# A hybrid diffusion trunk on eight cores: a plan of its own for the first attention stage, Hyena projections as guests inside the convolution blocks, and another order in the MLP

**Trace summary.** One profiled execution on the slowest core, in us unless ns is written; L12 is line 12 of the kernel. 1 busy time (PEld: TensorE's weight loads), 2 busy tenths in 40 slices (PEclk: granted clock), 3 DMA queues, 4 the chain that ended last, 5 costly groups with the idle time before them and its releaser, 6 DMA issues.

```text
span 3596.1 us, 50687 instructions; the slowest of 8 cores (3568.8 to 3596.1 us)
## 1 busy us (share of the span) xinstructions
PE 3152.9 (88%) x18244; PEld 1493.3 (42%) x18244; DVE 1773.6 (49%) x3014; ACT 1285.2 (36%) x1954; POOL 305.6 (8%) x399
## 2 busy tenths in 40 slices
PE   8996687668999989989997688899997898989997
PEld 2432344443444433344443222344443554644443
DVE  5552554445444433445345654453354656575338
ACT  4443234563122525641123568640232112124030
POOL 0000000000000100000000000000001332410000
PEclk9998899889999999999998899999998999999999
DMA  8868231006563775455645231184632111226131
GB/s 208 147 129 159 52 59 24 13 1 99 90 94 62 144 118 88 86 92 94 92 73 99 36 48 24 14 133 66 107 73 61 42 31 35 61 46 117 24 60 70
DMA packets 246648, 276.19 MB, mean 77 GB/s; under 512 B 14850, under 2 KB 224291, under 8 KB 246404
## 3 DMA queue, kind: packets, MB, share of 16 engines
q0 software_dynamic: 183600, 195.47, 35.8%
q1 hardware_dynamic: 62804, 77.48, 7.5%
HBM read 437.91 MB, written 26.28 MB: 129 GB/s over the span
## 4 chain that ended last, share of the span: by engine, by line
PE 71%; DVE 9%; ACT 8%; issue 6%; DMA 5%; SPq 0%; DVEq 0%; POOL 0%; ACTq 0%; POOLq 0%
PE psall L778 19%; PE psall L794 18%; PE psall L581 4%; PE psall L1999 4%; ACT PT L2343 4%; PE psall L1351 3%; PE psall L1033 3%; PE psall L1374 3%; PE psall L2092 2%; PE psall L1986 2%; PE psall L2133 2%; PE psall L1014 2%; PE psall L2151 2%; DMA tab<-na_tab 1%; ACT hT L609 1%
## 5 line engine op out<-in xcount | busy, mean ns | idle before, releaser
L778 PE MATMUL psall<-hT,ring 128*128 128x512 bf16 x3072 | 672.9, 381 | 28.4 <-ACT hT L609 28.4
L794 PE MATMUL psall<-ring,uT 128*128 128x512 bf16 x3072 | 668.3, 379 | 0.1
L2343 ACT ACTIVATE PT<-psall 128x1024 bf16<-128x1024 f32 (+4 forms) x480 | 457.5, 1012 | 220.8 <-PE psall L2092 133.8
L830 ACT ACTIVATE r<-psall 128x512 f32<-128x512 f32 x384 | 229.4, 600 | 764.7 <-PE psall L778 637.8
L778 PEld LDWEIGHTS psall<-hT,ring 128*128 128x128 bf16 x3072 | 300.8, 98 | 392.3 <-issue 37.2
L794 PEld LDWEIGHTS psall<-ring,uT 128*128 128x128 bf16 x3072 | 298.6, 98 | 361.5 <-issue 4.5
L664 DVE TENSOR_TENSOR psall<-psall,gate_bc 128x512 f32<-128x512 f32 x288 | 195.3, 694 | 455.2 <-PE psall L794 384.0
L872 DVE TENSOR_TENSOR uT<-r 128x512 bf16<-128x512 f32 x352 | 238.8, 690 | 361.5 <-ACT r L830 361.5
L1999 PE MATMUL psall<-ring,hT 128*128 128x512 bf16 x1056 | 267.3, 406 | 34.9 <-DVE rtB L2493 18.2
L2092 PE MATMUL psall<-qT,kT 64*128 64x512 bf16 (+4 forms) x896 | 175.8, 389 | 31.3 <-ACT PT L2343 24.2
L1585 DVE TENSOR_TENSOR t<-psall,Ht 128x512 f32<-128x512 f32 x192 | 122.6, 685 | 107.5 <-PE psall L1351 77.6
(11 more groups left out here) (216 smaller groups left out, 3864.9 us busy)
## 6 DMA issues: line engine op xcount, KB each, us to landing
ring<-mlp_w POOLq DMA_DIRECT2D x64, 1024.0 KB, 11.4
ring<-ada_w POOLq DMA_DIRECT2D x36, 1024.0 KB, 11.7
ring<-da_w_qkv POOLq DMA_DIRECT2D x14, 1024.0 KB, 14.1
ring<-na_w_qkv POOLq DMA_DIRECT2D x14, 1024.0 KB, 14.2
ada_ring<-ada_w POOLq DMA_DIRECT2D x12, 1024.0 KB, 12.5
tab<-na_tab POOLq DMA_DIRECT2D x16, 768.0 KB, 8.3
Ht<-Hscr SPq DMA_DIRECT2D x96, 128.0 KB
Hscr<-hst SPq DMA_DIRECT2D x80, 128.0 KB
```

What stands on the lines that cost most here:

```text
L778: m = pe.matmul(k.ps[:, b, :], lhsT=slot[:, kc, mb * 128:(mb + 1) * 128], rhs=k.hT[:, kc, tb * 512:(tb + 1) * 512], start=(kc == 0), stop= ...
L794: m = pe.matmul(k.ps[:, b, :], lhsT=k.uT[:, kq * 8 + kc, t * 128:(t + 1) * 128], rhs=slot[:, kc, :], start=(kq == 0 and kc == 0), stop=(kq ...
L830: act.activation(k.r32[:, r % 4, :], k.ps[:, b, :], AF.Relu).then_inc(*k.act_did.up("r", i, r))
L2343: act.activation(a.PT[:, pt_slot(run, n), :, 0:width], k.ps[:, p:p + 2, 0:width], AF.Exp, scale=0.125).then_inc(*k.act_did.up("P", i, run, n))
```

**Starting point.**

| | us |
|---|---|
| median of 3 runs | 3628.89 (3617.76 to 3993.29) |
| the profiled execution's own time | 3597.09 |
| span of the slowest core, the one shown | 3596.1 |
| spans of all 8 cores | 3568.8 to 3596.1 |
| TensorE busy in the span | 3152.9 (88%) |
| VectorE / ScalarE / GpSimd busy | 1773.6 / 1285.2 / 305.6 |
| mean granted TensorE clock, by core | 0.942 to 0.945 |

**Computes.**

```
for i in range(4):                       # D_MODEL 1024, D_FF 4096
    h = modulate(x, shift, scale)        # from silu(c) @ ada_w[i]
    mix = (diff_attention, neighbourhood_attention, grouped_query_attention, hyena)[i](h)
    x = layer_norm(alpha * x + gate * mix)
    h = modulate(x, shift2, scale2)
    x = layer_norm(alpha * x + gate2 * (relu(h @ w1) ** 2 @ w2))

# hyena, the context sequences and the latent sequence each by themselves
z, g1, g2 = split(conv3(h @ w_in), 3)    # a centred convolution of width 3 over the tokens
for o, g in ((0, g1), (1, g2)):
    z = g * (idft(dft(z) * H[o]))        # a long convolution for each channel
out = z @ w_o

# differential attention: 8 heads, two softmaxes each
q, k, v = split(h @ w_qkv, 3)            # latent q and k get a 2-D rotary
o = softmax(q1 k1) v - lam * softmax(q2 k2) v
out = (rms_norm(o, g) * (1 - lam_init)) @ w_o    # context k and v are outputs too
```

**Patch.** Four parts. (1) Differential attention gets a plan of its own: a token product and its transposes become two steps that stand apart ("pt" and "turn"), projections are spread singly over the ten pieces of a head step, a head's outputs are transposed three and four pieces into the next step, and SyncE issues the rotary tables at the first context piece and the gate and norm rows at the ninth, where all four loads came ahead of the stage. (2) In Hyena the four units of the contexts come among the first five of a block, with one latent unit in their middle, and seven latent ones follow. Banks 6 and 7 are then free after unit 4 (counted from 0), and projections ("guests") go there, up to four steps to a block: after units 5, 7, 8 and 10; the staging tile `v32` is handed out in four parts of 512 columns. The output product of tiles 0 and 1, with gate and add, moves into the last block. (3) In the first half of each MLP, four products more, over the contexts' and the first latent block, come ahead of the first that needs `hT` block 2. (4) The norm's last pass on tiles 0 to 3 moves from the end of the first and the last mixer into the MLP behind it.

```diff
 def mlp_order(i, half):
 
-    order = [("u", 0, 0), ("u", 0, 1), ("tr",), ("u", 0, 2), ("u", 1, 0), ("u", 1, 1), ("u", 1, 2), ("ada", 0),
-             ("u", 2, 0), ("u", 2, 1), ("u", 2, 2), ("ada", 1), ("u", 3, 0), ("u", 3, 1), ("u", 3, 2)]
+    if half == 0:
+        order = [("u", 0, 0), ("u", 0, 1), ("tr",), ("u", 1, 0), ("u", 1, 1), ("u", 0, 2), ("u", 1, 2), ("ada", 0)]
+    else:
+        order = [("u", 0, 0), ("u", 0, 1), ("u", 0, 2), ("u", 1, 0), ("u", 1, 1), ("u", 1, 2), ("ada", 0)]
+    order += [("u", 2, 0), ("u", 2, 1), ("u", 2, 2), ("ada", 1), ("u", 3, 0), ("u", 3, 1), ("u", 3, 2)]
     return [o for o in order if (o[0] != "ada" or i < DEPTH - 1) and (o[0] != "tr" or half == 0)]
...
                 if half == 0 and c > 0 and tb == 0:
-                    for t in ((4,), (6, 8), (10,))[c - 1]:
+                    for t in (((0, 4), (2, 6), (8, 10)) if i in (0, 3) else ((4,), (6, 8), (10,)))[c - 1]:
                         vec_affine(k, hs_in, (t, t + 1))
...
-UNITS = (("l", 0), (0, 0), ("l", 1), (1, 0), ("l", 2), (0, 1), ("l", 3), (1, 1), ("l", 4), ("l", 5), ("l", 6), ("l", 7))
+UNITS = ((0, 0), (1, 0), ("l", 0), (0, 1), (1, 1), ("l", 1), ("l", 2), ("l", 3), ("l", 4), ("l", 5), ("l", 6), ("l", 7))
+HY_BLOCKS = ((0, 0), (0, 1), (1, 0), (1, 1), (0, 2), (0, 3), (1, 2), (1, 3))
+GUESTS = {
+    (0, 0): ((0, 0, (2,), "l"), (0, 0, (3,), "l"), (1, 0, (2,), "l"), (1, 0, (3,), "l")),
+    (0, 1): ((2, 0, (0, 1), "c"), (2, 0, (0,), "l"), (2, 0, (1,), "l"), (0, 1, (0, 1), "c")),
...
 def hy_plan():
 
 
-    def chunks(part, d, which):
-        return [("in", part, d, ch, side) for ch in which for side in ("c", "l")]
-
-    order = [(0, 0), (0, 1), (1, 0), (1, 1), (0, 2), (0, 3), (1, 2), (1, 3)]
-    after = dict(zip(order, order[1:]))
-
-    def block(o, cb):
-        out = [("zt", o, cb, g) for g in range(3)] if (o, cb) == (0, 0) else []
-        out += [("F", o, cb, 0), ("F", o, cb, 1)]
-        for u in range(12):
-            if u + 2 < 12:
-                out.append(("F", o, cb, u + 2))
-            out.append(("I", o, cb, u))
-            if u == 8:
-                out.append(("E", o, cb, "c"))
-            if u >= 10 and (o, cb) in after:
-                out += [("zt",) + after[o, cb] + (g,) for g in ((0, 1) if u == 10 else (2,))]
-        out.append(("E", o, cb, "l"))
-        return out
-
-    plan = [("in", 0, 0, ch, "c") for ch in range(4)] + [("carry",)] + [("in", 0, 0, ch, "l") for ch in range(4)]
-    plan += chunks(1, 0, (0, 1, 2, 3))
-    for d in range(2):
-        plan += block(0, 2 * d) + [("aff", 4 * d)] + chunks(2, d, (0, 1)) + block(0, 2 * d + 1) + [("aff", 4 * d + 2)] + chunks(2, d, (2, 3))
-        plan += block(1, 2 * d) + ([("aff", 8)] + chunks(0, 1, (0, 1, 2, 3)) if d == 0 else [])
-        plan += block(1, 2 * d + 1) + ([("aff", 10)] + chunks(1, 1, (0, 1, 2, 3)) if d == 0 else [])
+
+    def steps(op, guest):
+        part, d, chs, side = guest
+        return [(op, part, d, ch, side) for ch in chs]
+
+    def guest(o, cb, n, *between):
+        if (o, cb) not in GUESTS:
+            return list(between)
+        g = GUESTS[o, cb][n]
+        return steps("in", g) + steps("mid", g) + list(between) + steps("fin", g) + steps("end", g)
+
+    def tokens(o, cb, g):
+        return [("zt", o, cb, g), ("ztok", o, cb, g)]
+
+    plan = [("in", 0, 0, ch, "c") for ch in range(4)] + [("in", 1, 0, ch, "c") for ch in range(2)]
+    plan += [("mid", 0, 0, ch, "c") for ch in range(4)] + [("fin", 0, 0, ch, "c") for ch in range(2)]
+    plan += [("tr", 0), ("tr", 1), ("tr", 2), ("tr", 3), ("hT", 0), ("hT", 1)]
+    plan += [("fin", 0, 0, ch, "c") for ch in (2, 3)] + [("end", 0, 0, ch, "c") for ch in range(4)]
+    plan += [("mid", 1, 0, 0, "c"), ("fin", 1, 0, 0, "c"), ("hT", 2), ("hT", 3), ("end", 1, 0, 0, "c"), ("mid", 1, 0, 1, "c"), ("fin", 1, 0, 1, "c"), ("end", 1, 0, 1, "c")]
+    plan += [("in", 1, 0, 2, "c"), ("mid", 1, 0, 2, "c"), ("in", 1, 0, 3, "c"), ("mid", 1, 0, 3, "c")]
+    plan += [("fin", 1, 0, 2, "c"), ("end", 1, 0, 2, "c"), ("fin", 1, 0, 3, "c"), ("end", 1, 0, 3, "c")]
+    for part, ch in ((0, 0), (0, 1), (1, 0), (1, 1)):
+        plan += [(op, part, 0, ch, "l") for op in ("in", "mid", "fin", "end")]
+    for g in range(3):
+        plan += tokens(0, 0, g)
+    plan += [("F", 0, 0, 0), ("F", 0, 0, 1)]
+    for n, (o, cb) in enumerate(HY_BLOCKS):
+        for u in range(9):
+            plan += [("F", o, cb, u + 2)]
+            if u == 8 and (o, cb) in GUESTS and n > 0 and n < 7:
+                plan += [("aff", 2 * n - 2), ("aff", 2 * n - 1)]
+            plan += [("I", o, cb, u)]
+            if u == 4:
+                plan += [("E", o, cb, "c")]
+            if u in (5, 7):
+                plan += guest(o, cb, (u - 5) // 2)
+        last = n == len(HY_BLOCKS) - 1
+        after = None if last else HY_BLOCKS[n + 1]
+        if last:
+            plan += [("out", 0), ("og", 0)]
+        plan += guest(o, cb, 2) + [("F", o, cb, 11), ("I", o, cb, 9)]
+        if last:
+            plan += [("I", o, cb, 10), ("out", 1), ("og", 1), ("I", o, cb, 11), ("E", o, cb, "l")]
+        else:
+            plan += tokens(*after, 0) + tokens(*after, 1) + [("I", o, cb, 10)] + guest(o, cb, 3, *tokens(*after, 2))
+            plan += [("F", *after, 0), ("I", o, cb, 11), ("E", o, cb, "l"), ("F", *after, 1)]
     return plan
...
-def in_banks(k, part, d, ch, side):
-
-    n = k.in_seq.setdefault((part, d, ch, side), None)
-    if side == "c":
-        return k.banks.take((4, 5), "in", part, d, ch, side, 0)
-    p = ((6, 7), (0, 1), (2, 3))[k.pair_turn % 3]
-    k.pair_turn += 1
-    k.banks.take((p[0],), "in", part, d, ch, side, 0)
-    k.banks.take((p[1],), "in", part, d, ch, side, 1)
-    return p[0]
+def hy_in_bank(part, d, ch, side):
+
+    early = {(0, 0, "c"): 4, (0, 1, "c"): 5, (0, 2, "c"): 0, (0, 3, "c"): 1, (1, 0, "c"): 6, (1, 1, "c"): 7, (1, 2, "c"): 0, (1, 3, "c"): 1,
+             (0, 0, "l"): 2, (0, 1, "l"): 4, (1, 0, "l"): 6, (1, 1, "l"): 0}
+    if d == 0 and (part, ch, side) in early:
+        return early[part, ch, side]
+    return 6 + ch % 2 if side == "c" else 6
...
     if u == 0:
-        for b in range(4):
+        for b in (6, 7):
             k.banks.take((b,), "acc", o, cb, b)
             pe.wait_ge(*free_bank(k, "acc", o, cb, b))
-    if u == 1:
-        for b in (6, 7):
+    if u == 2:
+        for b in range(4):
             k.banks.take((b,), "acc", o, cb, b)
             pe.wait_ge(*free_bank(k, "acc", o, cb, b))
     pe.wait_ge(*k.pool_did.at("Y", o, cb, u))
@@ -1384,13 +1424,9 @@
...
+        elif op == "out":
+            t = item[1]
+            if t == 0:
+                for hf in range(2):
+                    hyena_sums_before(k, ("o", hf))
+                    w["o", hf] = k.weights.take(HY_SLOTS, ("hy_w_o", None, 0, hf * 512))
+                for cb in range(4):
+                    pe.wait_ge(*k.vec_did.at("z", 1, cb, "c"))
+            for hf in range(2):
+                pe_out(k, hs, t, hf, lambda kc, t=t: h.zT[:, kc, t * 128:(t + 1) * 128], w["o", hf], (((6, 4)[t] + hf,)))
...
+def da_latent_core(fill):
+
+
+    plan, issued = [], 0
+    for n in range(160):
+        s, at = n // 10, n % 10
+        while issued < 160 and issued <= n + 2:
+            plan.append(("S", "l", issued))
+            issued += 1
+        if at == 0:
+            plan += fill.get((s, -1), [])
+            if issued < 160:
+                plan.append(("S", "l", issued))
+                issued += 1
+        plan.append(("AV", "l", n))
+        if at == 9:
+            plan.append(("fin", "l", s))
+        elif s > 0 and at in (3, 4):
+            plan.append(("unit" if at == 3 else "oT", "l", s - 1))
+        if at < 9:
+            plan += fill.get((s, at), [])
+    return plan
+
+
...
-        sp_load(k, a.ropec[:], rope("ropec"), "darope", 0)
-        sp_load(k, a.ropes[:], rope("ropes"), "darope", 1)
-        sp_gate(k, i, 0)
-        sp_lnbc(k, i, 0)
...
+        if kind == "da" and item == ("AV", "c", 0):
+            sp_load(k, a.ropec[:], rope("ropec"), "darope", 0)
+            sp_load(k, a.ropes[:], rope("ropes"), "darope", 1)
+        elif kind == "da" and item == ("AV", "c", 8):
+            sp_gate(k, i, 0)
+            sp_lnbc(k, i, 0)
```

More of the change, by code:

```diff
@@ L1302, in pe_inproj @@
     key = ("in", part, d, ch, side)
-    b0 = in_banks(k, part, d, ch, side)
+    b0 = hy_in_bank(part, d, ch, side)
+    for j in range(1 if side == "c" else 2):
+        k.banks.take((b0 + j,), *key, j)
     pe.wait_ge(*landed(k, w))
@@ L1403, in pe_hyena @@
                 k.pe_did.also("w", w[key])
-        elif op == "carry":
-            for cp in range(4):
-                pe_tr(k, hs_in, 2, cp, ALL8)
+        elif op == "tr":
+            pe_tr(k, hs_in, 2, item[1], (2 + item[1],))
         elif op == "zt":
@@ L1459, in act_inproj @@
     act, h = k.act, k.h
-    s = k.v_seq
-    k.v_seq += 1
+    s = k.in_number[(part, d, ch, side)]
+    at, earlier = k.in_place[s]
```

(96 more changed lines are left out.)

131 lines of the change are left out of this document (79 added, 52 removed), and 5 rows, old and new, of the table GUESTS.

**Estimate beforehand.** TensorE was taken to bound the whole kernel (88% of the span), but to wait on step order where the change acts. 51 + 45 + 20 + 22 = 138 us, shortened to 128: 3629 - 128 = 3501 us, between 3440 and 3570.

**Outcome.** New time over old: 0.9602, so faster.

The changed kernel takes 0.9602 of the time of the kernel before (95% interval 0.9565 to 0.9638). Its profiled execution took 3479.33 us where the one before took 3597.09; the slowest cores' spans are 3478.3 and 3596.1 us. The traces account for these 118 us (3.3%). The other undisturbed executions of the kernel before took 3617.8 to 3628.9 us and that of the changed one 3480.4, so the ratio holds some 26 us that the traces don't have, and the gain is between 118 and 144 us. Executions in which the cores of a die show a lower clock take longer: the comparisons leave them out, the profile of "one projection early" is one (so its waits are rough in size), and a mild form may be behind the 3617.8 to 3628.9 us, as on another chip the kernel before took 3590.3 us with all cores at clock 0.942 to 0.946 and 3617.2 us with some at 0.934.

A forecast was written before the change was run, and what follows sets the result against it.

The forecast's parts named there:

- held back 10: Whole kernel: the summed gain of 138 us was shortened to 128 for waits that the new orders bring.
- 45 us for the core: Differential attention's latent core: waits for head outputs and rotary, set apart by the new plan, and the clock together: 45 us.
- The 20 us for the loads: Differential attention: the 21.9 us wait for state staging stands behind loads that now go out later: minus 20 us.
- The MLP term: MLP: four products ahead cover the 28.4 us of waits for the transposed block, less moved norm passes: minus 22 us.
- The Hyena term: Hyena: idle time hidden by guests amid latent units, tail work moved into the last block, and clock: minus 51 us.
- The 30 us taken for the entry: Hyena's entry, where TensorE idles 27 of 81 us at clock 0.80: 30 us taken as gain.
- the 15 for the clock: Hyena: 15 us of gain from the granted clock that comes with less idle time.
- the price: Hyena's 8 blocks: two context units in a row give TensorE too little work, some 2 us each, 16 in all.

The follow-up runs named there:

- one projection early: Changed kernel with the first fill of each latent-core head step, mostly a projection, ahead of the previous step's last piece: 0.9841 of the kernel before, 3535 to 3544 us.

**Why the prediction held its time and missed its parts.**

The forecast was 3501 us, 128 below the kernel before. The changed kernel took 3479.3 and 3480.4 us, 144 below by the ratio (4.0%) and 118 by the profiled pair. The direction and the size hold. The parts behind them do not, and that the total came so near is in part luck: attention gave 28 us more than forecast (93 in place of 65), the MLPs 10 more, Hyena 45 less, and 10 were lost elsewhere, for which the forecast had held back 10.

**The main cause is the order of steps in the first attention's latent core.** The forecast took 45 us for the core and 20 for the entry of the stage; the stage gave 93 (551.4 to 458.3 us). With the attention plan alone (its loads and norm passes moved with it), everything else old, the kernel fell by 87 us, 0.9758 of its time, and its attention stage took 458.4 us. The stage does the same matmuls as before; 72 us of the gain are idle time of TensorE (158 to 86) and some 22 are busy time (396 to 373), that is, the clock. 54 of the 72 are in the latent core, 14 in the entry. With the changed plan but each head step's projections and transposes in one row, the same 1900 matmuls of the latent core took 314 us in place of 232, and the stage 541.0. So most of the 93 us hang on one property of the new plan: a projection stands alone between two pieces of attention, and its transposes come some pieces later, when the rotary is done.

**The mechanism was named rightly, and its size was off.** The prediction read two waits, 35.7 us for VectorE's head outputs and 34.0 for the rotary ahead of transposes, and took 45 us for them and the clock together. Only 17.5 of the 34.0 us were in the latent core. In the new plan the first wait is 9.6 us there and the second 11.9, so they account for some 32 of the core's 54 us of idle time; the rest is smaller waits, 7.6 us of the MLP's transposes for ScalarE and 6.8 of the output products for VectorE's add among them. Both named waits can be brought on alone. With the projections in one row the transposes' wait for the rotary rose from 11.9 to 56.9 us, and the stage grew by 83. With one fill per head step moved ahead of the head's last piece, the values' matmul waited 56.2 us for the output banks, where it had waited 9.6, and the kernel was some 60 us slower. Each of these waits is larger than in the kernel before, and 83 and 60 add up to more than the gain; so the runs show that the gain needs both orders, and how the 93 us divide between them stays open. VectorE works its list in order: a rotary that stands ahead of a finished head's output also holds up that output, which frees the banks that TensorE needs. The Trainium skill, "PSUM — Partial Sum Buffer", section "Engine vs sequencer instructions", says the same of these queues: "ScalarE/VectorE/GpSimdE queues are strict FIFO." The run with the fill moved agrees: VectorE, idle for 6.68 us, did the rotary first and the head's output behind it, while TensorE idled 4.59 us. The term of the sum that was too small is the latent core's, 45 us: it lost 54 us of idle time, and its busy time fell by 40, of which some 15 are matmuls that now stand ahead of it or behind it and some 25 are the clock, which rose from 0.86 to 0.97 (with the projections in one row the same matmuls took 221 us in place of 197, at 0.87). The Trainium skill, "TensorE: Matmul & The Clock Gate", section "What's actually happening", puts the clock's part as "the default state is throttled, and activity releases the throttle"; the run with the projections in one row agrees, with the same work at 0.87 in place of 0.97.

**The 20 us for the loads were wrong as a gain.** The wait for the state staging did vanish, and the entry of the stage became 12 us shorter. But 21.9 us was the wait of the slowest core; the others had 7.3 to 20.1. And with the loads put in front again the whole stage was only 3.3 us longer, although ScalarE then waited 20.8 us for the staging once more: behind the staging stands a wait of 8 to 15 us for the weight of the first query projection, and it shows as soon as the first one is gone.

**The MLP term was right and 10 us too small.** The forecast was 22 us, from four waits that sum to 28.4. All four are gone, and the four MLPs are 8.2, 6.8, 6.9 and 10.0 us shorter, 32 in all; their granted clock went from 0.99 to 1.00. In the kernel with the attention plan alone, whose MLPs have the old order, they are not shorter at all (360.6, 361.9, 361.1 and 343.8 us).

**The Hyena term failed.** The forecast was 51 us; the stage gave 5.6 (545.2 to 539.6), its length differs by more than that between cores (539 to 547 us before, 539 to 552 after), and the old Hyena behind the new attention took 537.3, so the new order is worth nothing that shows. Two of its steps held. The entry fell from 80.6 to 39.2 us and the tail from 59.4 to 48.7, part of which is work moved into the blocks. The guests' own waits all but went: TensorE's waits for the projections' last pass in the blocks fell from 26.9 to 5.1 us. Two things failed. The 30 us taken for the entry are more than the 27 that TensorE idled there, and the 15 for the clock did not come: over the stage the granted clock rose from 0.91 to 0.95, but TensorE's busy time for the same 2848 matmuls stayed near 466 us. The larger miss is the price, taken as 2 us a block for context units in a row, 16 us in all. In the blocks, TensorE's waits for the products with the filter rose from 12.0 to 49.6 us and those for the sums from 0.1 to 9.0. Together that is 47 us more, near 6 a block. The blocks' total idle time rose from 42.8 to 64.2 us, and that of the whole stage stayed near 78. Only a part of it sits at the context units. The rest sits at the end of a block, where the next block's tokens need a bank that a product must free, and that product stands behind a norm pass and a guest's passes in VectorE's list (21.5 us in seven waits of the tokens' transposes). VectorE itself sat idle 123.2 us in 30 waits for ScalarE's pass on a guest. More buffers for the filter took VectorE's wait for the loads away (30.8 us) and 3.6 us off the stage. A turn of context and latent units, with the guests later, made the stage 34 us longer. How much of the 47 us the context units cost by themselves stays open, as that run moved the guests too.

**The rest.** Neighbourhood and grouped-query attention took 3.0 and 5.9 us longer, also with the attention plan alone (4.0 and 5.2). The prediction has no term for them, though the change does touch them. In the whole kernel, though not in the cut diff, `core_plan` now puts the first scores of each core ahead of its first projections; up to the last values of these stages that costs nothing (348.5 us before and 346.8 after, 388.3 and 387.8). The loss comes behind them: the first product of the next MLP waits 4.1 and 5.5 us for VectorE's last add, a wait that the kernel before does not have. The code suggests why. PSUM banks are handed out in turn; the first attention's plan draws 96 times from the turn of eight where it drew 62 times, so the last output products of the later stages lie in other banks than before, and the MLP's first product meets one that is still in use. No run tested this by itself.

**What to carry to other kernels.**

Where one engine feeds two chains of another, look at the list order of the engine between them: a step that waits for TensorE, placed ahead of one that frees TensorE's bank, costs a wait each time round, and here the place of a single fill per head step was worth some 60 us of 3500. Put foreign work in one piece at a time, and set what depends on it some pieces later; price the granted clock with the gaps, since 82 us of difference over the same 1900 matmuls were 57 of gaps and 25 of clock. Before a wait is booked as gain, ask what stands right behind it: of 21.9 us for the staging 3.3 were real, and in Hyena the waits that the guests lost came back as waits for the products queued behind them. Read a wait on all cores, as the slowest one's can be the longest by chance. And where banks are handed out in turn, look at the joints of stages that you did not mean to change: two waits there took back 9.6 us.

**What the runs showed of the hardware that was not expected.**

GpSimd's sums and VectorE's norm pass slow each other when they run together. The timeline of the changed kernel at the end of a Hyena block, on core 5 (start, duration, engine, what; in brackets the idle time before and who ended it):

```profile
2714.67 1.71 POOL L1496 TENSOR_TENSOR Y<-t 128x256 bf16<-128x256 f32 x1
2715.72 1.75 DVE L704 SCALAR_TENSOR_TENSOR x<-x,lnmv,lnbc 128x1024 f32<-128x1024 f32 x1
...
2717.56 1.28 DVE L708 SCALAR_TENSOR_TENSOR x<-x,lnmv,lnbc 128x1024 f32<-128x1024 f32 x1
...
2718.77 1.28 DVE L1603 SCALAR_TENSOR_TENSOR v<-psall,swc,v 128x1023 f32<-128x1023 f32 x1
...
2720.15 1.28 DVE L1617 SCALAR_TENSOR_TENSOR gT<-psall,swc,v 128x1023 bf16<-128x1023 f32 x1
2721.34 1.28 DVE L1635 TENSOR_TENSOR t<-psall,Ht 128x512 f32<-128x512 f32 x2
...
2722.77 0.44 PE L1368 MATMUL psall<-ident_sb,zT 128*128 128x128 bf16 x5 [3.35 <-DVE t L1635]
2722.83 0.72 POOL L1495 TENSOR_TENSOR Y<-t 128x256 bf16<-128x256 f32 x1 [6.45 <-DVE t L1635]
```

A sum takes 1.71 us beside the norm pass and 0.72 alone, and the norm pass 1.75 us beside it and 1.28 alone. It is so on all eight cores: the 96 sums of the stage that run wholly beside norm passes take 1.57 to 1.71 us, and the other 1440 take 0.71 to 0.74, also those beside VectorE's products, which read PSUM. Over the stage the sums' mean went from 723 and 725 ns to 776 and 785 ns, since the norm passes now stand inside the blocks. The same rows show the wait at the block's end: norm passes, then a guest's two passes, then the products (L1635), and TensorE's transposes 3.35 us idle until those.
